# Weight loads of an 8-core two-layer decoder trunk: from SP DMAs with cast instructions to casting DMAs issued by GpSimd

## Chip, cores and metric

The kernel runs on the 8 cores of one Trainium2 chip. Every core executes the same program on its own share of the batch: one prompt of 2048 tokens and 16 sample sequences of 4 tokens. The cores exchange nothing. The metric is the device time of the slowest core in microseconds (us), as a median of runs.

## What is computed

The reference, cut to the steps that the text speaks of:

```
x -> rmsnorm -> z = h @ w_in_ab -> u, q, k, v, g
   S5 state-space mixer on u (scan over time, GLU with glu_w)
   retention on q, k, v (rotary embedding, 4 heads, chunks of 128 tokens)
   x += concat(y_s5, silu(g) * o) @ w_out_ab
x += conv_ffn(rmsnorm(x))           # w_gate, w_up, w_down, causal conv of width 3
x -> rmsnorm -> z = h @ w_in_c -> q, f, i, g      # HGRN2, 8 heads, 128x128 states
   x += (gated linear recurrence) @ w_out_c
x += conv_ffn(rmsnorm(x))
y = rmsnorm(x); every recurrent state is returned too
```

All weights come in fp32. The matmuls take bf16 operands.

## The kernel before

**Order of the work.** The program is written out in full, without loops on the chip. It runs twice over a segment of 1024 prompt tokens (`NSEG` = 2). Each segment passes load_x, the first mixer (`_mixer_ab`: the u projection, `_ret_part`, `_s5_part`, then the output projection), the FFN, the second mixer (`_mixer_c`), the FFN again, and `final`. Inside a stage the tokens stand in chunks of 512 (c = 0 and 1), and in the first segment the 64 sample tokens are a third chunk (c = 2).

**How the engines are tied together.** `Sched` (lines 39 to 186) keeps one list of instructions for each engine, in program order, and works out semaphore waits from tiles: a reader waits for the writer of its tile, a writer waits for the writer and the readers before it. An engine that waits holds up everything behind it in its own list. `barrier` (line 134) makes every engine, SP too, wait for all others; one stands at the end of every stage.

**Weights.** `load_w` (lines 344 to 352) brings a weight block of K x 128 rows and n columns into a bf16 tile. It cuts the block into pieces of 1024 fp32 words for each partition (512 KB). For each piece SP issues a DMA into one of four staging slots (`wstage`, line 453), and a cast instruction copies the slot into the bf16 tile: on ACT (ScalarE) as a rule, on DVE (VectorE) in `_mixer_c`. A slot is filled again only when its cast is done. `load_sw` (lines 1333 to 1342) does the same for a block whose two column halves are swapped, with two DMAs and one ACT cast.

**Who uses it.**
- u projection (line 920): 4 blocks of 8 x 128 x 128, two bf16 tiles in turn.
- `_ret_part`: `Wv` and `Wg` (8 x 128 x 512 each) once in a segment (lines 1328, 1329). Then, for every chunk, 8 heads (4 of q, 4 of k), each with one `load_w` and one `load_sw` (lines 1392, 1393) into the four tiles `wqk`, two heads deep. A head is 1 MB of weights.
- `_s5_part`: `gluw` once in a segment. Its B matrices have their own staging and ACT casts (line 1055), which stay.
- output projections: `wout` in one tile of 4 MB of fp32 (lines 944, 1745). The first matmul needs the whole tile.
- FFN (line 517): 22 column blocks f in groups of 6, 6, 5 and 5. `load_gu` fetches the gate and up blocks of f + 2 while f is computed (four tiles each). `load_d` fetches a group's down block (2.5 or 3 MB) at the group's start, into one of two tiles `wdt`; the tile of two groups ago is read by `phase_b`, which runs at the end of the group between. For every f and chunk POOL (GpSimd) prepares two columns of the convolution (lines 607 to 623).
- `_mixer_c`: for every chunk 8 heads; `load_head` (line 1581) fetches four blocks in the order f, v, g, q for the head after the one that is computed, into eight tiles `wts`. In each head POOL makes one small copy (`ebl`, line 1630) late in the head's chain. After the eighth head the recurrence runs over the chunk.

In the trace all instructions bear line 173, since one helper emits them. They are told apart by engine, tile and shape.

Of the kernel before, what the change touches and what calls it, by code (L numbers as in the profile page):

```python
# [13 lines left out]
KT = 8  # L14
# [9 lines left out]

ENGS = ["pe", "act", "dve", "pool", "sp"]
NDSEM = 24


class Tile:
    __slots__ = ("name", "ap", "w", "r")  # L30

    def __init__(self, name, ap=None):
        self.name = name
        self.ap = ap
        self.w = None
        self.r = {}


class Sched:

    def __init__(self, nc):
        self.nc = nc
        self.ops = {e: [] for e in ENGS}
        self.serial = {e: 0 for e in ENGS}
        self.nvc = len(ENGS) + NDSEM
        self.vc = {e: [0] * self.nvc for e in ENGS}
        self.snap = {e: [None] for e in ENGS}
        self.pe_inc = set()
        self.dsem_val = [0] * NDSEM
        self.dsem_next = 0  # L50
        self.eidx = {e: i for i, e in enumerate(ENGS)}
        self.out_dma = {}

# [47 lines left out]
        self.ops[eng].append((fn, waits, s, None))  # L101
        return tok

    def dma(self, fn, reads=(), writes=()):
        eng = "sp"
        waits = []
        for t in reads:
            if t.w is not None:
                self._need(eng, t.w, waits)
        for t in writes:  # L110
            if t.w is not None:
                self._need(eng, t.w, waits)
            for d in list(t.r.values()):
                self._need(eng, d, waits)
        k = self.dsem_next
        self.dsem_next = (k + 1) % NDSEM
        if self.dsem_val[k] > 0:
            self._need(eng, ("d", k, self.dsem_val[k]), waits)
        self.dsem_val[k] += 16
        tok = ("d", k, self.dsem_val[k])  # L120
        if reads:
            self.out_dma[k] = self.dsem_val[k]
        self.serial[eng] += 1
        s = self.serial[eng]
        for t in writes:
            t.w = tok
            t.r = {}
        for t in reads:
            t.r[("d", k)] = tok
        self.snap[eng].append(tuple(self.vc[eng]))  # L130
        self.ops[eng].append((fn, waits, s, k))
        return tok

# [12 lines left out]
    def finish(self):  # L146
        waits = []
        for e in ENGS:
            if e != "sp" and self.serial[e] > 0:
                self._need("sp", ("e", e, self.serial[e]), waits)  # L150
        for k in range(NDSEM):
            if self.dsem_val[k] > 0:
                self._need("sp", ("d", k, self.dsem_val[k]), waits)
        self.ops["sp"].append((None, waits, None, None))
# [125 lines left out]
class Prog:  # L280
# [62 lines left out]

    def load_w(self, dst, src, K, n, cast_eng="act"):
        srcv = src.rearrange("(k p) n -> p k n", p=128)
        kk = max(1, 1024 // n)
        for k0 in range(0, K, kk):
            k1 = min(K, k0 + kk)
            st = self.wstage.next()
            sv = st.ap[:, 0:(k1 - k0) * n].rearrange("p (k n) -> p k n", n=n)  # L350
            self.dma(sv, srcv[:, k0:k1, :], reads=[], writes=[st])
            self.cp(cast_eng, dst.ap[:, k0:k1, :], sv, reads=[st], writes=[dst])

    def build(self):
        nc = self.nc
        with ExitStack() as es:
            self.es = es
            self._declare_dram()
            self._alloc(es)
            self._body()  # L360
            self.sch.finish()
            sems = {e: es.enter_context(nc.semaphore("sem_" + e)) for e in ENGS}
            dsems = [es.enter_context(nc.semaphore("dsem%d" % k)) for k in range(NDSEM)]
            block = es.enter_context(nc.Block())
            self.sch.emit(sems, dsems, block)
        return nc
# [923 lines left out]
def _ret_part(self, seg, yTr):  # L1290
    nc = self.nc
# [36 lines left out]
    self.load_w(Wv, self.w_in_ab[:, 1536:2048], KT, 512)  # L1328
    self.load_w(Wg, self.w_in_ab[:, 2048:2560], KT, 512)
    wqk = Rot([ar.alloc("wqk%d" % i, [KT, 128], BF16) for i in range(4)])  # L1330
    comp = {}

    def load_sw(dst, c0):
        srcv = self.w_in_ab.rearrange("(k p) n -> p k n", p=128)
        st = self.wstage.next()
        if st.name not in comp:
            comp[st.name] = Tile(st.name + "_c")
        st2 = comp[st.name]
        sv = st.ap[:, 0:KT * 128].rearrange("p (k n) -> p k n", n=128)
        self.dma(sv[:, :, 0:64], srcv[:, :, c0 + 64:c0 + 128], writes=[st])  # L1340
        self.dma(sv[:, :, 64:128], srcv[:, :, c0:c0 + 64], writes=[st2])
        self.cp("act", dst.ap, sv, [st, st2], [dst])

    ws = [512, 512, NSMP]
    qT = ar.alloc("qT", [4, 512], BF16)
# [42 lines left out]
    for (c, c0, n) in chunks:  # L1388
        for which, base, dst in (("q", 512, qT), ("k", 1024, kT)):
            for h in range(4):  # L1390
                wn, wsw = wqk.next(), wqk.next()
                self.load_w(wn, self.w_in_ab[:, base + h * 128: base + (h + 1) * 128], KT, 128)
                load_sw(wsw, base + h * 128)
                pn, psw = self.pbank(), self.pbank()
                for k in range(KT):
                    self.mm(pn.ap[:, 0:n], wn.ap[:, k, :], self.hT[c].ap[:, k, 0:n], k == 0, k == KT - 1, [wn, self.hT[c]], [pn])
                for k in range(KT):
                    self.mm(psw.ap[:, 0:n], wsw.ap[:, k, :], self.hT[c].ap[:, k, 0:n], k == 0, k == KT - 1, [wsw, self.hT[c]], [psw])
                a, b2 = rt.next(), rt.next()
                self.tt(V, a.ap[:, 0:n], pn.ap[:, 0:n], cosT.ap[:, c0:c0 + n], ALU.mult, [pn, cosT], [a])  # L1400
                self.tt(V, b2.ap[:, 0:n], psw.ap[:, 0:n], sinT.ap[:, c0:c0 + n], ALU.mult, [psw, sinT], [b2])
                if c == 2 and which == "q":
                    self.tt(V, qs32.ap[:, h, :], a.ap[:, 0:n], b2.ap[:, 0:n], ALU.add, [a, b2], [qs32])
                    self.cp("act", dst.ap[:, h, 0:n], qs32.ap[:, h, :], [qs32], [dst])
                else:
                    self.tt(V, dst.ap[:, h, 0:n], a.ap[:, 0:n], b2.ap[:, 0:n], ALU.add, [a, b2], [dst])
# [352 lines left out]
```

How the kernel before makes its waits and increments, by code:

```python
        def run(eng):  # L162
            h = handles[eng]
            for fn, waits, s, dk in self.ops[eng]:
                for d in waits:
                    if d[0] == "e":
                        v = pe_rank[d[2]] if d[1] == "pe" else d[2]
                        h.wait_ge(sems[d[1]], v)
                    else:
                        h.wait_ge(dsems[d[1]], d[2])
                if fn is None:
                    continue
                ins = fn()
                if dk is not None:
                    ins.then_inc(dsems[dk], 16)
                elif eng == "pe":
                    if s in pe_rank:
                        ins.then_inc(sems[eng], 1)
                elif eng != "sp":
                    ins.then_inc(sems[eng], 1)
```

## Time and profile before

| | |
|---|---|
| time, median of 3 runs | 3966.26 us (3964.29 to 4041.65) |
| span of the profiled execution, slowest core | 3946.4 us |
| spans of the 8 cores | 3914.3 to 3946.4 us |
| busy: PE, DVE, ACT, POOL | 59%, 53%, 36%, 22% of the span |
| DMA queue of SP | 351.71 MB, 32.3% of what 16 DMA engines could give |

The span runs from the first to the last instruction. For the profiled execution nothing is recorded beside the span, so its span is its time as far as it is known; the median of the timed runs lies 19.9 us above it. A timeline row reads: start in us, duration in us, engine, line, operation, output <- input, count; in brackets the engine's idle time before it and what ended it. A windows row reads: the stretch, its length, then busy time and count for PE, PEld, DVE, ACT and POOL, the granted TensorE clock as a share of full speed, the DMA engines' busy share, and GB/s.

### The profile page before, as it was taken

What the parts mean: (1) busy time and instruction counts of PE and PEld (TensorE: products, weight loads), DVE (VectorE), ACT (ScalarE), POOL (GpSimd) and SP (SyncE); (2) the same over time, 40 slices, a digit from 0 to 9 for tenths busy, and PEclk for the clock granted to TensorE, in tenths of its full rate; (3) what the DMA queues carried; (4) which work ended last, traced back from release to release, by engine and by line L of the source; (5) the groups of instructions that cost most, each with busy time, mean ns of one, the idle gap of its engine ahead of it and who ended that gap; (6) DMA issues with size and microseconds to landing.
All of it is one profiled execution on the core that took longest, in us unless ns stands there. A gap on an engine that the chain in (4) does not pass through costs nothing.

```text
span 3946.4 us, 46501 instructions; the slowest of 8 cores (3914.3 to 3946.4 us)
## 1 busy us (share of the span) xinstructions
PE 2344.3 (59%) x13207; PEld 1266.9 (32%) x13207; DVE 2087.2 (53%) x3413; ACT 1409.8 (36%) x2486; POOL 853.0 (22%) x1712
## 2 busy tenths in 40 slices
PE   4555132324898676475897456132346987874996
PEld 2224021212344243362343323021222432442343
DVE  2232896922565645432665323796934656452655
ACT  4442101023643545303643344101016535453742
POOL 0001275720110021130210001175721100210210
PEclk9885555556999868557999688555568997666998
DMA  3535100002631625563630352100016418132641
GB/s 97 137 86 150 54 1 1 0 5 90 169 104 42 177 58 150 131 167 103 170 113 21 115 149 65 56 0 0 1 43 178 138 38 211 50 82 91 192 118 43
DMA packets 566113, 354.68 MB, mean 90 GB/s; under 512 B 94316, under 2 KB 538340, under 8 KB 565604
## 3 DMA queue, kind: packets, MB, share of 16 engines
q1 hardware_dynamic: 565860, 351.71, 32.3%
q8 instruction: 109, 1.79, 0.2%
q14 instruction: 144, 1.18, 0.1%
HBM read 328.60 MB, written 23.06 MB: 89 GB/s over the span
## 4 chain that ended last, share of the span: by engine, by line
PE 33%; DVE 20%; DMA 14%; ACT 12%; issue 9%; POOL 8%; SPq 3%; DVEq 1%; ACTq 0%; POOLq 0%
PE ps L173 33%; DVE arena L173 19%; ACT arena L173 11%; POOL arena L173 7%; DMA arena<-w_in_c 4%; SPq L173 3%; DMA arena<-wu 3%; DMA arena<-w_in_ab 2%; DMA arena<-hg 1%; ACT L173 1%; DMA arena<-xp 1%; DVE Shg L173 1%; DMA arena<-ret 1%; DMA arena<-w_out_ab 1%; DVEq L168 1%
## 5 line engine op out<-in xcount | busy, mean ns | idle before, releaser
L173 PE MATMUL ps<-arena 128*128 128x512 bf16 (+6 forms) x11512 | 2081.9, 340 | 1147.0 <-POOL arena L173 504.8
L173 PEld LDWEIGHTS ps<-arena 128*128 128x128 bf16 (+3 forms) x11512 | 1080.1, 117 | 2132.5 <-issue 1436.3
L173 POOL TENSOR_TENSOR arena<-arena 128x512 bf16<-128x512 f32 (+5 forms) x777 | 559.3, 737 | 664.3 <-DVE arena L173 553.5
L173 ACT CAST arena<-arena 128x1024 bf16<-128x1024 f32 (+3 forms) x472 | 450.7, 974 | 556.4 <-PE ps L173 149.4
L173 ACT COPY arena<-ps 128x2 f32<-128x2 f32 (+9 forms) x394 | 123.6, 316 | 1107.0 <-PE ps L173 1065.5
L173 DVE TENSOR_TENSOR arena<-arena 128x2 f32<-128x2 f32 (+9 forms) x701 | 402.9, 592 | 184.0 <-ACT arena L173 120.8
L173 DVE SCALAR_TENSOR_TENSOR arena<-ps,consts_sb,arena 128x511 f32<-128x511 f32 (+3 forms) x392 | 289.7, 739 | 249.5 <-ACT arena L173 230.1
L173 DVE TENSOR_TENSOR arena<-ps,arena 128x512 f32<-128x512 f32 (+2 forms) x409 | 257.8, 656 | 309.0 <-PE ps L173 201.4
L173 ACT ACTIVATE arena<-arena 128x512 f32<-128x512 f32 (+3 forms) x512 | 270.3, 544 | 331.3 <-DVE arena L173 281.4
L173 DVE TENSOR_TENSOR xT<-xT,ps 128x512 f32<-128x512 f32 (+1 forms) x400 | 236.1, 594 | 269.1 <-PE ps L173 247.3
L173 POOL COPY arena<-arena 128x2 f32<-128x2 f32 (+4 forms) x174 | 34.7, 200 | 1385.5 <-ACT arena L173 1385.5
L173 DVE SCALAR_TENSOR_TENSOR arena<-xT,consts_sb,arena 128x512 bf16<-128x512 f32 (+3 forms) x200 | 131.6, 658 | 300.2 <-ACT arena L173 281.1
L173 ACT ACTIVATE arena<-ps,consts_sb 128x512 f32<-128x512 f32 (+1 forms) x298 | 205.2, 693 | 97.1 <-PE ps L173 73.2
L173 PE MATMUL ps<-arena,onesb 128*128 128x512 bf16 (+1 forms) x233 | 93.3, 552 | 211.7 <-ACT arena L173 211.7
L173 DVE TENSOR_TENSOR arena<-arena,ps 128x512 bf16<-128x512 f32 (+2 forms) x268 | 163.1, 610 | 102.5 <-PE ps L173 95.8
L173 DVE TENSOR_TENSOR_SCAN arena<-arena 128x512 f32<-128x512 f32 (+1 forms) x168 | 200.8, 1195 | 19.0 <-ACT arena L173 5.0
L173 PE MATMUL ps<-identb,arena 128*64 128x128 bf16 (+1 forms) x664 | 79.1, 300 | 154.0 <-DVE arena L173 136.7
L173 DVE CAST arena<-arena 128x1024 bf16<-128x1024 f32 (+1 forms) x161 | 109.3, 705 | 80.2 <-DMA arena<-w_in_c 79.9
L173 POOL TENSOR_TENSOR arena<-arena,consts_sb 128x512 bf16<-128x512 bf16 (+2 forms) x33 | 35.0, 1062 | 526.6 <-DVE arena L173 245.8
L173 PE MATMUL ps<-consts_sb,arena 128*128 128x128 f32 (+6 forms) x474 | 82.9, 342 | 83.0 <-DMA arena<-xp 30.8
L173 ACT ACTIVATE arena<-ps 128x512 f32<-128x512 f32 (+5 forms) x197 | 84.5, 453 | 102.5 <-PE ps L173 97.6
L173 ACT ACTIVATE arena<-xT 128x512 bf16<-128x512 f32 (+1 forms) x200 | 110.7, 553 | 26.9 <-DMA conv_s<-arena 6.5
(51 smaller groups left out, 1115.1 us busy)
## 6 DMA issues: line engine op xcount, KB each, us to landing
arena<-w_in_c SPq DMA_DIRECT2D x160, 512.0 KB, 6.9
arena<-wg SPq DMA_DIRECT2D x88, 512.0 KB, 5.5
arena<-wu SPq DMA_DIRECT2D x88, 512.0 KB, 6.1
arena<-wd SPq DMA_DIRECT2D x88, 512.0 KB, 4.4
arena<-w_in_ab SPq DMA_DIRECT2D x64, 512.0 KB, 6.6
arena<-w_in_ab SPq DMA_DIRECT2D x80, 256.0 KB, 6.2
arena<-xp SPq DMA_DIRECT2D x16, 512.0 KB, 3.7
arena<-w_out_ab SPq DMA_DIRECT2D x16, 512.0 KB, 5.2
```

Source lines behind the costliest of these rows:

```text
L168: h.wait_ge(sems[d[1]], v)
L173: ins = fn()
```

## The change

`load_w` issues one DMA on GpSimd's queue, from the fp32 weight in DRAM to the bf16 tile, for the whole block. `load_sw` issues two such DMAs, one for each half. No staging slot and no cast instruction is used for weights any more. The DMAs of GpSimd get 16 semaphores of their own, used in turn. Everything that such a DMA has to wait for is now waited for on GpSimd, in GpSimd's program order.

```diff
+NPSEM = 16
...
-    def dma(self, fn, reads=(), writes=()):
-        eng = "sp"
+    def dma(self, fn, reads=(), writes=(), eng="sp"):
...
-        k = self.dsem_next
-        self.dsem_next = (k + 1) % NDSEM
+        if eng == "sp":
+            k = self.dsem_next
+            self.dsem_next = (k + 1) % NDSEM
+        else:
+            k = NDSEM + self.psem_next
+            self.psem_next = (self.psem_next + 1) % NPSEM
         if self.dsem_val[k] > 0:
             self._need(eng, ("d", k, self.dsem_val[k]), waits)
...
     def load_w(self, dst, src, K, n, cast_eng="act"):
         srcv = src.rearrange("(k p) n -> p k n", p=128)
-        kk = max(1, 1024 // n)
-        for k0 in range(0, K, kk):
-            k1 = min(K, k0 + kk)
-            st = self.wstage.next()
-            sv = st.ap[:, 0:(k1 - k0) * n].rearrange("p (k n) -> p k n", n=n)
-            self.dma(sv, srcv[:, k0:k1, :], reads=[], writes=[st])
-            self.cp(cast_eng, dst.ap[:, k0:k1, :], sv, reads=[st], writes=[dst])
+        self.sch.dma(partial(self.nc.gpsimd.dma_start, out=dst.ap[:, 0:K, :], in_=srcv), [], [dst], eng="pool")
...
     def load_sw(dst, c0):
         srcv = self.w_in_ab.rearrange("(k p) n -> p k n", p=128)
-        st = self.wstage.next()
...
-        self.dma(sv[:, :, 0:64], srcv[:, :, c0 + 64:c0 + 128], writes=[st])
-        self.dma(sv[:, :, 64:128], srcv[:, :, c0:c0 + 64], writes=[st2])
-        self.cp("act", dst.ap, sv, [st, st2], [dst])
+        self.sch.dma(partial(self.nc.gpsimd.dma_start, out=dst.ap[:, :, 0:64], in_=srcv[:, :, c0 + 64:c0 + 128]), [], [dst], eng="pool")
+        self.sch.dma(partial(self.nc.gpsimd.dma_start, out=dst.ap[:, :, 64:128], in_=srcv[:, :, c0:c0 + 64]), [], [dst], eng="pool")
```

## Rows read from the trace of the kernel before

**Rows 1.** The page: busy time by engine, and the chain that ended last.
```profile
PE 2344.3 (59%) x13207; PEld 1266.9 (32%) x13207; DVE 2087.2 (53%) x3413; ACT 1409.8 (36%) x2486; POOL 853.0 (22%) x1712
...
PE 33%; DVE 20%; DMA 14%; ACT 12%; issue 9%; POOL 8%; SPq 3%; DVEq 1%; ACTq 0%; POOLq 0%
```

**Rows 2.** Windows: two S5 stretches, four with weight loads.
```profile
400.00:895.00 495.00, 126.34 (x944) 93.42 (x944) 361.06 (x513) 50.81 (x108) 244.69 (x356) 0.52 0.04 12
2481.00:2922.00 441.00, 111.86 (x802) 81.76 (x802) 343.58 (x475) 39.79 (x77) 241.71 (x344) 0.52 0.06 19
92.00:112.00 20.00, 0.00 (x0) 0.00 (x0) 0.00 (x0) 8.82 (x9) 0.00 (x0) 0.50 0.93 255
2304.00:2340.00 36.00, 30.47 (x122) 11.55 (x121) 15.26 (x22) 15.67 (x15) 5.62 (x5) 0.93 0.92 223
1307.00:1395.00 88.00, 60.60 (x264) 25.95 (x264) 56.46 (x83) 52.52 (x92) 3.43 (x9) 0.89 0.92 239
895.00:911.00 16.00, 0.00 (x0) 0.00 (x0) 0.00 (x0) 8.19 (x8) 0.00 (x0) 0.50 0.75 262
```

**Rows 3.** Groups by form: the casts, and POOL's largest elementwise instructions (mean ns).
```profile
L173 ACT CAST arena<-arena 128x1024 bf16<-128x1024 f32 x412 | 421.8, 1041 | 503.3 <-PE ps L173 149.4 <-DMA arena<-w_in_ab 104.4 <-DMA arena<-wg 90.3
L173 DVE CAST arena<-arena 128x1024 bf16<-128x1024 f32 x160 | 109.1, 708 | 80.2 <-DMA arena<-w_in_c 79.9 <-issue 0.2
L173 POOL TENSOR_TENSOR arena<-Shg,arena 128x1024 f32<-128x1024 f32 x32 | 61.1, 1909 | 0.6
L173 POOL TENSOR_TENSOR arena<-arena 128x512 bf16<-128x512 f32 x289 | 407.9, 1437 | 224.0 <-DVE arena L173 218.8 <-DMA hg_p<-Shg 5.0
```

**Rows 4.** Instructions on wg and w_in_c: SP's issue (ns min/median/max), landing.
```profile
L173 SPq DMA_DIRECT2D arena<-wg x88: 367/378/2043, 945.7 to 3836.1; - x88
...
DMA to landing us min/median/max: 4.2/6.9/9.1
```

**Rows 5.** Timeline, retention heads, first two passes: ACT's casts, PE.
```profile
113.74 1.04 ACT L173 CAST arena<-arena 128x1024 bf16<-128x1024 f32 x1 [1.16 <-DMA arena<-w_in_ab]
...
150.77 1.05 ACT L173 CAST arena<-arena 128x1024 bf16<-128x1024 f32 x1 [1.73 <-DMA arena<-w_in_ab]
...
206.62 15.68 PE L173 MATMUL ps<-arena 128*128 128x512 bf16 x64 [1.77 <-ACT arena L173]
...
239.96 1.04 ACT L173 CAST arena<-arena 128x1024 bf16<-128x1024 f32 x1 [0.91 <-DMA arena<-w_in_ab]
```

**Rows 6.** Timeline of PE and POOL inside the FFNs: group boundaries, one f.
```profile
1061.77 37.62 PE L173 MATMUL ps<-arena 128*128 128x512 bf16 x230 [9.52 <-DVE arena L173]
...
3060.05 60.59 PE L173 MATMUL ps<-arena 128*128 128x512 bf16 x280 [1.03 <-DVE arena L173]
...
3060.11 0.18 POOL L173 COPY arena<-arena 128x2 f32<-128x2 f32 x1 [2.73 <-ACT arena L173]
...
3062.68 0.19 POOL L173 TENSOR_TENSOR arena<-arena 128x1 f32<-128x1 f32 x1
```

**Rows 7.** Timeline of POOL's small copies and ACT in the second mixer.
```profile
3290.23 0.19 POOL L173 COPY arena<-arena 128x8 f32<-128x8 f32 x1 [91.94 <-ACT arena L173]
...
3337.02 1.08 ACT L173 ACTIVATE arena<-ps 128x512 f32<-128x512 f32 x2
...
3343.72 0.19 POOL L173 COPY arena<-arena 128x8 f32<-128x8 f32 x1 [8.39 <-ACT arena L173]
3352.30 0.19 POOL L173 COPY arena<-arena 128x8 f32<-128x8 f32 x1 [8.38 <-ACT arena L173]
```

**Rows 8.** Timeline of ACT and PE where an FFN starts.
```profile
2963.86 1.04 ACT L173 CAST arena<-arena 128x1024 bf16<-128x1024 f32 x1 [35.31 <-DMA arena<-wg]
...
2970.20 5.67 ACT L173 ACTIVATE arena<-xT 128x512 bf16<-128x512 f32 x8
...
952.24 2.21 ACT L173 CAST arena<-arena 128x1024 bf16<-128x1024 f32 x2
...
1005.14 7.50 PE L173 MATMUL ps<-arena 128*128 128x512 bf16 x40 [7.62 <-DVE arena L173]
```

More of the change, by code:

```diff
@@ L44, in __init__ @@
         self.serial = {e: 0 for e in ENGS}
-        self.nvc = len(ENGS) + NDSEM
+        self.nvc = len(ENGS) + NDSEM + NPSEM
         self.vc = {e: [0] * self.nvc for e in ENGS}
@@ L48, in __init__ @@
         self.pe_inc = set()
-        self.dsem_val = [0] * NDSEM
+        self.dsem_val = [0] * (NDSEM + NPSEM)
         self.dsem_next = 0
+        self.psem_next = 0
         self.eidx = {e: i for i, e in enumerate(ENGS)}
@@ L122, in dma @@
             self.out_dma[k] = self.dsem_val[k]
-        self.serial[eng] += 1
-        s = self.serial[eng]
+        s = None
+        if eng == "sp":
+            self.serial[eng] += 1
+            s = self.serial[eng]
+            self.snap[eng].append(tuple(self.vc[eng]))
         for t in writes:
@@ L129, in dma @@
             t.r[("d", k)] = tok
-        self.snap[eng].append(tuple(self.vc[eng]))
         self.ops[eng].append((fn, waits, s, k))
@@ L150, in finish @@
                 self._need("sp", ("e", e, self.serial[e]), waits)
-        for k in range(NDSEM):
+        for k in range(NDSEM + NPSEM):
             if self.dsem_val[k] > 0:
@@ L362, in build @@
             sems = {e: es.enter_context(nc.semaphore("sem_" + e)) for e in ENGS}
-            dsems = [es.enter_context(nc.semaphore("dsem%d" % k)) for k in range(NDSEM)]
+            dsems = [es.enter_context(nc.semaphore("dsem%d" % k)) for k in range(NDSEM + NPSEM)]
             block = es.enter_context(nc.Block())
@@ L1330, in _ret_part @@
     wqk = Rot([ar.alloc("wqk%d" % i, [KT, 128], BF16) for i in range(4)])
-    comp = {}
     def load_sw(dst, c0):
         srcv = self.w_in_ab.rearrange("(k p) n -> p k n", p=128)
-        st = self.wstage.next()
[L1336 to L1339, printed above, removed]
-        self.dma(sv[:, :, 0:64], srcv[:, :, c0 + 64:c0 + 128], writes=[st])
-        self.dma(sv[:, :, 64:128], srcv[:, :, c0:c0 + 64], writes=[st2])
-        self.cp("act", dst.ap, sv, [st, st2], [dst])
+        self.sch.dma(partial(self.nc.gpsimd.dma_start, out=dst.ap[:, :, 0:64], in_=srcv[:, :, c0 + 64:c0 + 128]), [], [dst], eng="pool")
+        self.sch.dma(partial(self.nc.gpsimd.dma_start, out=dst.ap[:, :, 64:128], in_=srcv[:, :, c0:c0 + 64]), [], [dst], eng="pool")
     ws = [512, 512, NSMP]
```

## Prediction

> **What bounds the kernel now.** I read the page first. PE is the busiest engine with 59% of the span and the largest part of the chain, 33%; ACT, which does most of the casts, is busy 36% and holds 12% of the chain, DMA 14%, POOL 8% [rows 1]. So no engine is full, and what the casts are worth depends on the stage. The windows say where weights move at all: the two S5 stretches, 936 us together, run at a DMA share of 0.04 and 0.06, so nothing there can change. Where a stage loads weights, the DMA engines run at a share of 0.75 to 0.93 and 223 to 262 GB/s, PE, ACT and DVE below that [rows 2]. These stretches wait for the transfer, and the casts stand in its shadow.
>
> The change takes away 404 ACT casts (412 in the group less the 8 of S5's B matrices) of 1041 ns, 421 us, and 160 DVE casts of 708 ns, 113 us [rows 3]. It also takes 604 DMAs off SP and puts 490 on POOL, which must generate them in order with its own work. The question is how much of the 534 us lay on the path, and what a DMA costs POOL.
>
> **The price that no row shows.** POOL issues no DMA in this trace. Let d be POOL's time for one DMA of 1024 rows (128 partitions by 8), the form of 472 of the 490. Low end: SP issues the same rows in 0.37 us [rows 4]. High end: POOL steps through 512 elements of a two-input instruction in 1437 ns, 2.8 ns a step; with one step for the read and one for the write of each row, 1024 x 2 x 2.8 = 5.7, with 0.2 to start 5.9 us [rows 3]. I take one pass of 1024 steps, POOL's 1909 ns instruction, on top of SP's issue: d = 1.91 + 0.37 = 2.28 us. It is nearest to that row, because writing descriptors is a loop over 1024 rows. For what a cast does to the transfer I take nothing: reads stay the same rows, writes are halved. Bounds: a tenth less time, and twice the time (the rival below).
>
> **Part by part, at d = 2.28.**
>
> *Retention heads* (5 passes of 8 heads). A head needs three such DMAs. Now it costs (150.77 - 113.74) / 7 = 5.3 us in the first pass; a later pass, with four heads loaded ahead through tiles and staging, takes from 206.62 to 241.0, 34.4 us [rows 5]. PE's own work is 16 matmuls of 216 ns (60.59 / 280), 3.5 us [rows 6]. Afterwards POOL is the slowest: 3d and 0.1 for its waits = 6.9 us. Only two heads can be loaded ahead, and each load waits on POOL until PE has freed a tile. A pass is then 3.5 (first head) + 6.84 + 3 (landing of the third head) + 5 x 6.9 = 48 us, 13.6 more. Five passes: +68.
>
> *Second mixer* (28 head intervals of the prompt, 7 of the samples). POOL's small copies come every 8.87 us ((3352.30 - 3290.23) / 7), and never faster than 8.57 (8.38 + 0.19) [rows 7]. DVE's casts, 2.8 us a head, are hidden but for those 0.3. Afterwards the load for head i+2 is queued on POOL behind the copy of head i. Copy to copy two heads later: three DMAs generated 6.84, landing 4.2 - 0.4 = 3.8 [rows 4], 8 matmuls 1.7, ACT from the second exponential to the copy 6.2 (3343.72 - 3337.02 - 0.5), 18.5 us for two heads, 9.3 for one; POOL alone, 4d + 0.3 = 9.4, so 9.4. That is +0.55 x 28 = +15. The 7 sample intervals, now 7.7 on the same copies, go to 9.4: +12. At three chunk starts the second head's load now waits for POOL's last step of the recurrence, +5 each, +14. At the two stage starts DVE casted two heads before it did anything for the first; without that -4 each, -8. Together +33.
>
> *FFN* (4 of them). At its start ACT casts the first four blocks, waiting for DMA, before the rmsnorm: it is held until 2970.20, while without them it would start at the barrier near 2960, -10.3; in the first segment the casts run from 952.24 to 958.8, -6.5. Then six casts of the down block hold the first ACT work on f; PE fills its eight PSUM banks and stops 7.6 us in the first segment [rows 8], next to nothing in the second. 2 x (6.5 + 7) + 2 x 10.5 = -48. Inside, PE sets the pace: 32 x 0.216 = 6.9 us an f, and the casts cost it nothing. POOL's new load, 2d + 2.8 for its convolution columns (3060.11 to 3062.87) [rows 6] = 7.4, is above that, but `phase_b` gives 20 us in each group in which POOL only waits; this cover lasts until d = 2.66, beyond which each 1 us of d costs some 190 us over the 16 groups. At a boundary ACT's down casts now stop PE for 9.5 us in the worst case (1061.77) and 1 us in the mildest [rows 6]; over three boundaries the second segment loses 6, the first 16. Afterwards `load_d` waits on POOL for `phase_b`, without the 2 MB that staging had brought ahead, and the next f's blocks queue behind it: 0.75d + 4 MB at 250 GB/s + 1.5 for landing = 19.2 us, less the 13.8 of two f's already loaded and 1.7 since the gate block is first: 3 to 4 us for 6 blocks, about 2 for 5; 7.6 an FFN. 4 x 7.6 - 2 x (16 + 6) = -13. Together -61.
>
> *The rest.* Output projections: the same transfer, 14 us at full rate, with d ahead in place of a last cast behind, +1.3 x 4 = +5. `Wv` and `Wg`: two DMAs in place of eight, transfer-bound at 0.93 [rows 2], +3 for both segments. The u projection loses a cast and gains a later load: 0. `gluw` and S5: 0, POOL is idle when it is issued.
>
> Sum: 68 + 33 - 61 + 8 = +48 us on the profiled 3946.4, 1.2%. The median of the timed runs lies 19.9 above that span; I carry this over: 3966 + 48 = 4014 us.
>
> The same sum at other d. At 0.37 the heads keep to the transfer's 4.7 and 8.57: -15 - 25 - 60 - 4 = -104, 3862 us. At 1.2: -3 - 10 - 60 + 1 = -72, 3894. At 3: 134 + 152 + 3 + 12 = +301, 4267. At 5.9 every loading stage runs at POOL's pace (17.8 us a retention head, 23.9 a mixer head): 395 + 620 + 545 + 30 = +1590, 5556. Within 2% (79 us, about what a measurement of this kernel can tell from no change) means d between 1.1 and 2.4.
>
> **Rivals.**
>
> *Generation is cheap* (d below 1.1): 3862 to 3887, faster by 2 to 2.6%. For it: SP's 0.37. Against it: a small POOL instruction on 128x2 already takes 0.18 [rows 6], and a DMA names 1024 rows. The Trainium skill speaks for it: "DMA: Bandwidth & Descriptors", Anatomy of one DMA, says that many descriptors can be emitted before their generation adds to the cost, and puts the first byte of a GpSimd DMA at about 1 us against 0.6 for SP's. By the difference, an estimate from that page, d would be 0.8 and the time near 3880; no run here has such a DMA yet.
>
> *POOL becomes the bound of every loading stage* (d from 3 upward), the slower side: 4267 at 3, 5556 at 5.9. It decides from d = 2.66, where the FFN's cover ends too. For it: POOL's 2.8 ns steps [rows 3]. Against it: its other forms are quicker.
>
> *The cast slows the transfer to half*: 2 MB for a mixer head would take 17.4 us in place of 8.7 (239 GB/s) [rows 2], a retention head 9.4; a 6-block FFN group would move 9.4 MB in 79 us against PE's 62. 131 + 349 + 187 + 88 = +755, 4721. It decides from 10% slower on, since the loading stretches stand at a share of 0.9. For it: nothing in the trace; against it: the written bytes are halved.
>
> *The casts are hidden anyway, and so is POOL's work*: that is the forecast's neighbourhood, -72 to +79. A further rule speaks against the change. The Trainium skill, "SBUF — State Buffer", SBUF: two separate sides, says that GpSimd can't write descriptors while DVE holds their shared port in its fast copy modes. The change itself removes DVE's 160 copies of that kind; what is left on DVE in these stages reads PSUM or two tensors, so I give this no term.
>
> **How the numbers follow.** The forecast's case, d between 1.1 and 3 with an unslowed transfer, has 0.55, its own range 3887 to 4267; of this 0.36 lies under d = 2.4, within 2%, and 0.19 above. Cheap generation 0.18, faster. Generation above 3 us 0.14 and a slowed transfer 0.13 are both slower. That makes faster 0.18, same 0.36, slower 0.46. The predicted time is the first case's 4014. For the range I leave out the upper half of the third case (d above 4.5) and the tails, 0.2 in all: 3862 to 4721.
>
> **What would show it.** DMA instructions on POOL: their length is d, and their count 490. If 2.3 us: retention heads every 6.9 us, small copies every 9.4 us, PE unbroken inside the FFN groups, rmsnorm 6 to 10 us earlier at each FFN's start, S5 stretches unchanged at 495 and 441 us. Copies back at 8.57 would show the cheap rival; POOL busy without gaps in the FFN the dear one; a landing time twice that of [rows 4] with POOL idle the slowed transfer. The prediction fails if d is far off, if POOL's DMAs don't queue in order with its compute, or if the staging slots bring more ahead than I see.

## The result and the profile after

The changed kernel takes 3987.64 us in the median of 21 runs; the kernel before took 3976.16 us in the 21 runs beside it. The ratio is 1.0031, 95% interval 1.0020 to 1.0043. That is 12 us more: no change by the 2% bound, but a sure small loss. The forecast was +48. The ratio leaves out executions in which half of the chip ran some per cent longer at a lower granted clock; the medians hold them.

12 us is what is left of two large numbers. Core 7 is the slowest of the profile before; the table sets its stages beside the same core's after. A stage runs from one marked DMA of SP's queue to the next (the loads of `s_sp` and `conv`, the stores of `conv_s`, `s5im_p`, `conv_p`, `hg_p` and `y_p`), as their starts stand in the timeline. So an output projection lies at the end of the S5 and mixer stages in the first segment, and at the start of the FFN stages in the second.

| stage, core 7 | before, us | after, us | change | forecast |
|---|---|---|---|---|
| to S5 in both segments (u projection, `Wv`, `Wg`, retention; in the second also the first segment's `final`) | 400.1 + 335.2 | 446.5 + 376.4 | +87.6 | +71 |
| S5 (in the first segment with the output projection) | 545.3 + 430.2 | 542.4 + 427.9 | -5.2 | +5 (all outputs) |
| FFN, four times (in the second segment with the output projection ahead) | 325.3 + 319.3 + 323.1 + 325.2 | 283.8 + 282.9 + 304.4 + 304.7 | -117.1 | -61 |
| second mixer (in the first segment with its output projection) | 556.2 + 338.2 | 586.3 + 354.8 | +46.7 | +33 |
| final | 32.5 | 33.0 | +0.5 | 0 |
| sum | 3930.7 | 3943.2 | +12.5 | +48 |

That core 7 comes to +12.5, next to the timed +12, is partly chance. As a mean of all eight cores of the same two executions, the rows change by +97, -1, -108, +38 and +1 us, +27 in sum: one core differs from another by 10 to 20 us. The two large terms and the mixer's stand well above that.

The page of after, its slowest core: busy time, the chain, and the DMA queue of GpSimd ("software_dynamic"; packets, MB, share of 16 engines).

```profile
PE 2351.0 (59%) x13207; PEld 1270.7 (32%) x13207; DVE 1983.9 (50%) x3253; ACT 1025.5 (26%) x2082; POOL 1288.6 (32%) x2202
...
q0 software_dynamic: 503456, 147.88, 36.6%
...
PE 42%; DMA 16%; DVE 15%; ACT 9%; POOL 8%; issue 8%; DVEq 0%; ACTq 0%; SPq 0%; POOLq 0%
```

ACT lost 384 us of busy time and DVE 103 [rows 1], and PE's part of the chain rose from 33% to 42%. Groups by form, core 7, POOL's DMAs: the mean of one is the d of the prediction.

```profile
L180 POOL DMA_DIRECT2D arena<-w_in_c x160 | 140.6, 901 | 162.1 <-DVE arena L180 150.1 <-issue 11.9
L180 POOL DMA_DIRECT2D arena<-w_in_ab x132 | 116.2, 891 | 499.0 <-DMA arena<-w_in_ab 201.9 <-ACT arena L180 187.1 <-PE ps L180 89.4
...
L180 POOL DMA_DIRECT2D arena<-w_out_ab x2 | 1.9, 962 | 21.5 <-DMA s5im_s<-arena 19.2 <-DMA s5im_p<-arena 2.3
...
L180 POOL DMA_DIRECT2D arena<-glu_w x2 | 1.6, 816 | 29.0 <-ACT arena L180 29.0
```

d is 0.89 to 0.96 us for 1024 rows, not 2.28, and 0.82 for the 512 rows of `glu_w`. The second row holds the surprise: POOL stood 201.9 us waiting for a DMA of `w_in_ab`, ahead of its next DMA of `w_in_ab`. The prediction has 0.1 us a head for POOL's waits. Timeline, core 7, POOL in the first pass of retention heads, and the landing times of that stretch:

```profile
107.12 2.62 POOL L180 DMA_DIRECT2D arena<-w_in_ab  x3 [17.90 <-DMA arena<-w_in_ab]
114.91 2.63 POOL L180 DMA_DIRECT2D arena<-w_in_ab  x3 [5.17 <-DMA arena<-w_in_ab]
...
DMA to landing us min/median/max: 3.4/5.3/5.8
```

Three DMAs in 2.63 us, then 5.17 us of idleness until one has landed: 7.8 us a head, where [rows 5] gave 5.3. The wait sits between the two halves of a swapped block. `Sched.dma` makes a writer wait for the last writer of its tile, and both halves write tile `dst`. Before, the second half went to a stand-in of its own (`st2` in `comp`, in the diff's removed lines) and waited for nothing.

POOL in the second mixer, core 7, first chunk:

```profile
1354.04 0.19 POOL L180 COPY arena<-arena 128x8 f32<-128x8 f32 x1 [11.19 <-ACT arena L180]
1354.61 3.50 POOL L180 DMA_DIRECT2D arena<-w_in_c  x4 [0.38 <-issue]
1362.62 0.19 POOL L180 COPY arena<-arena 128x8 f32<-128x8 f32 x1 [4.51 <-ACT arena L180]
1363.18 3.51 POOL L180 DMA_DIRECT2D arena<-w_in_c  x4 [0.38 <-issue]
1375.26 0.19 POOL L180 COPY arena<-arena 128x8 f32<-128x8 f32 x1 [8.57 <-ACT arena L180]
1375.83 3.50 POOL L180 DMA_DIRECT2D arena<-w_in_c  x4 [0.38 <-issue]
1383.84 0.19 POOL L180 COPY arena<-arena 128x8 f32<-128x8 f32 x1 [4.51 <-ACT arena L180]
```

Copies come in pairs, 8.57 us and then mostly 11 to 13 us apart, where the chunk of [rows 7] had 8.6 to 9.5. Each load of the next-but-one head starts right behind a copy, as the prediction said, and POOL is idle at least 4.5 us between.

PE's first matmul of the rmsnorm ahead of an FFN, core 7: before in the first and the second segment, then after in the second.

```profile
964.58 3.39 PE L173 MATMUL ps<-arena,onesb 128*128 128x512 bf16 x8 [12.70 <-ACT arena L173]
...
2976.01 3.57 PE L173 MATMUL ps<-arena,onesb 128*128 128x512 bf16 x8 [17.06 <-ACT arena L173]
```

```profile
2998.50 3.57 PE L180 MATMUL ps<-arena,onesb 128*128 128x512 bf16 x8 [6.71 <-ACT arena L180]
```

The first FFN, core 7: PE's timeline after, then windows: the matmuls before (985 to 1265) with two slices around a stop, and the matmuls after (1022 to 1267).

```profile
1001.39 3.57 PE L180 MATMUL ps<-arena,onesb 128*128 128x512 bf16 x8 [6.19 <-ACT arena L180]
...
1021.71 60.30 PE L180 MATMUL ps<-arena 128*128 128x512 bf16 x384
1082.20 184.75 PE L180 MATMUL ps<-arena 128*128 128x512 bf16 x1200 [0.19 <-DMA arena<-wg]
```

```profile
985.00:1265.00 280.00, 255.12 (x1589) 119.63 (x1587) 177.49 (x389) 135.95 (x263) 44.00 (x216) 0.95 0.39 110
1045.00:1055.00 10.00, 7.25 (x48) 3.33 (x46) 2.03 (x7) 6.55 (x8) 0.00 (x0) 1.00 0.54 152
1055.00:1065.00 10.00, 3.23 (x8) 1.20 (x9) 4.31 (x9) 5.90 (x12) 2.03 (x10) 0.57 1.04 267
```

```profile
1022.00:1267.00 245.00, 244.81 (x1585) 119.30 (x1584) 176.89 (x389) 81.64 (x201) 82.83 (x257) 1.00 0.55 59
```

PE no longer stops inside [rows 6, 8]: its idle time goes from 24.9 to 0.2 us. Its busy time for the same matmuls falls too, from 255.1 to 244.8 us, as the granted clock goes from 0.95 to 1.00 of full speed (2.4 GHz). The 0.95 is a mean over the two levels, 1.00 and 0.50: of the 10 us slices of the window before, those from 1015 to 1055 stand at 1.00, and the next, with most of a stop of 9.52 us [rows 6], at 0.57.

### The profile page after: what moved, and what is told of

It is laid out like the page before. It is cut to its first block, busy times and chain, and to the rows that moved or that the text cites. A ratio compares the mean times of both kernels' runs of the same rounds, so it can differ in the third digit from the quotient of the medians.

```text
span 3977.0 us, 44590 instructions; the slowest of 8 cores (3949.4 to 3977.0 us)
## 1 busy us (share of the span) xinstructions
PE 2351.0 (59%) x13207; PEld 1270.7 (32%) x13207; DVE 1983.9 (50%) x3253; ACT 1025.5 (26%) x2082; POOL 1288.6 (32%) x2202
## 3 DMA queue, kind: packets, MB, share of 16 engines
q0 software_dynamic: 503456, 147.88, 36.6%
q1 hardware_dynamic: 60580, 55.98, 4.7%
## 4 chain that ended last, share of the span: by engine, by line
PE 42%; DMA 16%; DVE 15%; ACT 9%; POOL 8%; issue 8%; DVEq 0%; ACTq 0%; SPq 0%; POOLq 0%
PE ps L180 42%; DVE arena L180 14%; ACT arena L180 8%; POOL arena L180 8%; DMA arena<-w_in_ab 6%; DMA arena<-w_in_c 3%; DMA arena<-hg 1%; ACT L180 1%; DMA arena<-xp 1%; DVE Shg L180 1%; DMA arena<-wg 1%; DMA arena<-w_out_ab 1%; DMA arena<-w_out_c 1%; DMA arena<-ret 1%; DMA y_p<-arena 1%
## 5 line engine op out<-in xcount | busy, mean ns | idle before, releaser
L180 POOL DMA_DIRECT2D arena<-w_in_ab x132 | 116.4, 892 | 516.5 <-DMA arena<-w_in_ab 221.1
L180 POOL DMA_DIRECT2D arena<-w_in_c x160 | 140.6, 901 | 161.3 <-DVE arena L180 149.3
L180 ACT CAST arena<-ps 128x512 bf16<-128x512 f32 (+2 forms) x77 | 39.7, 519 | 373.8 <-PE ps L180 373.8
```

The lines of the kernel that those rows point to most:

```text
L180: ins = fn()
```

## Experiments

All are edits of the changed kernel. Ratios are to the kernel before, run beside them, with 95% intervals; us are worked out with 3966.

**The halves apart.** Each half of the swapped block gets a token of its own.

```diff
+    comp = {}
     def load_sw(dst, c0):
+        if dst.name not in comp:
+            comp[dst.name] = Tile(dst.name + "_c")
...
-        self.sch.dma(..., in_=srcv[:, :, c0:c0 + 64]), [], [dst], eng="pool")
+        self.sch.dma(..., in_=srcv[:, :, c0:c0 + 64]), [], [comp[dst.name]], eng="pool")
+        return comp[dst.name]
```

> The changed kernel, but the two half loads of the column-swapped retention block carry a token of their own each, so that the second no longer waits on POOL for the landing of the first; PE waits for both. Theory A (the wait between the halves costs the retention its 100 us: 2.63 us for three DMAs and 5.3 us of waiting make the 8.0 us of a head): heads come every 5 us or so, the generation of 2.63 us being hidden under the transfer of 1 MB, about 4 us; five passes of eight heads win 80 to 105 us against the changed kernel, and the time falls to about 3890, 2% under the kernel before. Theory B (retention lost because the staging slots had brought four heads ahead where two tiles pairs now allow two, and because POOL's own work of the recurrence stands ahead of the loads): the heads stay near 8 us and the time moves by less than 20 us.

Measured: 0.9754 (0.9738 to 0.9771), -98 us, which is 110 under the changed kernel. The stages to S5 fall by 58.3 and 48.9 us on core 7, to 388.2 and 327.5, under those of before. POOL in the same pass:

```profile
116.61 2.73 POOL L180 DMA_DIRECT2D arena<-w_in_ab  x3 [1.90 <-PE ps L180]
120.17 2.62 POOL L180 DMA_DIRECT2D arena<-w_in_ab  x3 [0.83 <-PE ps L180]
```

POOL now waits for PE to free a tile, and the loads of the pass's last six heads go out between 113.83 and 142.76, 4.8 us a head. The wait between the halves is shown as the retention's loss, all of it: what is won beyond the 87.6 us, some 20, is what the change without that wait is worth there.

**Retention back on SP.** `Wv`, `Wg` and the heads' blocks use the old `load_w` and `load_sw`.

> The changed kernel with the retention's loads alone (Wv, Wg, the blocks of the heads) back on SP's queue through staging and ACT's casts. Measures the retention's term by itself: if the stage tables are right that it lost 46 to 68 us in the first and 46 to 51 us in the second segment, the time falls by about 100 us, to 3885 to 3890. By the sum of the prediction (+68 and +3) it would fall by 71. Beside the run with the halves apart it tells what of the loss is the wait (equal: all of it; that run slower by 20 us or more: look-ahead matters as well).

Measured: 0.9844 (0.9812 to 0.9875), -62 us, which is 74 under the changed kernel: near the prediction's 71 and short of the 100 of the stage tables. But the stages to S5 (390.0 and 329.3 us on core 7) win 104, as the stage tables had it, and are within 2 us of those with the halves apart. The difference lies in the FFN of the second segment, whose code is that of the changed kernel: 319 and 338 us on core 7 at a granted clock of 0.90 and 0.84, where the changed kernel has 304 and 305 at 0.93 and 0.92. On cores 0, 1, 4 and 5 of the same execution those FFNs take 304 to 305 us too. So only the stages are read from this run: once the wait is gone, casting loads are no slower than staged loads in the retention. As a mean of the eight cores they are 10 us faster (712 against 722).

**The second mixer's heads two ahead.** Twelve tiles for eight, in the staging slots' space.

```diff
-    nxt_w = load_head(0)
+    pend = [load_head(0), load_head(1)]
...
-        wq, wf, wv, wg = nxt_w
-        if wi + 1 < len(work):
-            nxt_w = load_head(work[wi + 1][3])
+        wq, wf, wv, wg = pend.pop(0)
+        if wi + 2 < len(work):
+            pend.append(load_head(work[wi + 2][3]))
```

> The changed kernel, but the second mixer loads its heads two ahead, not one, into twelve tiles, not eight (the four new ones lie in the staging slots that no load uses now). Theory A (the mixer lost 35 to 45 us because a load is generated only after the copy two heads before, and its landing of 7 us then stands on the path): small copies come every 8.6 us again without the long intervals of 11 to 14 us, and the time falls by 35 to 50 us. Theory B (the mixer lost because casting DMAs land more slowly, or POOL's DMAs delay its copies): the long intervals stay, less than 10 us.

Measured: 0.9905 (0.9871 to 0.9939), 50 us under the changed kernel. The two mixer stages of core 7 take 553.8 and 331.5 us, 9 less than before in sum. Copies:

```profile
1357.22 0.19 POOL L180 COPY arena<-arena 128x8 f32<-128x8 f32 x1 [4.51 <-ACT arena L180]
...
1365.80 0.19 POOL L180 COPY arena<-arena 128x8 f32<-128x8 f32 x1 [4.50 <-ACT arena L180]
...
1374.37 0.19 POOL L180 COPY arena<-arena 128x8 f32<-128x8 f32 x1 [4.51 <-ACT arena L180]
```

Every 8.57 us, the floor of [rows 7]. The loss was the loop of copy, load and landing, with a head loaded only one ahead; casting DMAs as such cost the mixer nothing.

**Down blocks back.** `load_d` alone uses the old `load_w`, with ACT's casts.

> The changed kernel with the down blocks alone of the FFN back on SP's queue through staging and ACT's casts; gate and up blocks stay on POOL. The FFN won 105 us in the stage tables where the prediction said 61 (starts 48, inside 13). Theory A (the starts are the part that the gate and up casts held, 6.5 us in the first segment's two and 10.3 in the second's two, some 34 us; the rest, some 70, is PE's stalls at the down casts): this run loses 60 to 75 us against the changed kernel. Theory B (as the prediction had it, a small gain inside): it loses 13 to 30 us.

**Gate and up blocks back.** `load_gu` alone uses the old `load_w`.

> The changed kernel with the FFN's gate and up blocks alone back on SP's queue with ACT's casts; the down blocks stay on POOL. The run with the down blocks alone put back lost only 16 us against the changed kernel (0.4%). Theory A (the gate and up casts cost nearly all of it, at the starts and inside): this run loses 75 to 90 us. Theory B (the stalls inside come from both kinds of cast meeting on ACT at a group's start, so that either being gone is enough): only the starts are lost, 34 us and up to 15 beside.

Measured: down blocks 1.0071 (1.0051 to 1.0091), 16 us over the changed kernel; gate and up 1.0148 (1.0129 to 1.0167), 46 over. Together 62, where the change won 117: the other 55 us are lost only when both kinds of cast are there, and taking either kind away wins them. In both expectations theory B came true: 16 us of 13 to 30, and the starts with little beside. The stages of core 7 say where. With gate and up back, the segments lose differently: 7.3 and 6.7 us in the first, 17.8 and 18.7 in the second. PE in the second segment of that run:

```profile
3010.45 3.57 PE L180 MATMUL ps<-arena,onesb 128*128 128x512 bf16 x8 [24.64 <-ACT arena L180]
...
3035.27 226.31 PE L180 MATMUL ps<-arena 128*128 128x512 bf16 x1040 [1.97 <-DVE arena L180]
```

The second segment's loss is the start, where PE waits 24.6 us for the rmsnorm, 17.9 more than in the changed kernel; after the start its 1040 matmuls run unbroken, though ACT casts two blocks an f again. With the down blocks back the stages lose 9.2 and 11.9 us in the first segment, 0.9 and 1.0 in the second.

**FFN alone.** Retention and second mixer on SP as before; the rest as changed.

> The change made in the FFN, the u projection, the output projections and the S5 gate alone: retention and second mixer back on SP's queue with their casts. If the stage tables are right that the FFN won about 105 us and the u projection and output projections some 10, the ratio to the kernel before is 0.970 to 0.974. By the prediction's terms (FFN -61, output projections +5) it would be 0.986.

Measured: 0.9696 (0.9675 to 0.9717), -121 us. As the table said. The FFN stages of core 7 hold 111 us of it, not far from twice the prediction's FFN term.

**The price taken.** The kernel with the halves apart, with one more POOL instruction ahead of each load.

```diff
+    def slow(self):
+        t = self.wstage.tiles[3]
+        self.tt("pool", t.ap[:, 0:560], t.ap[:, 0:560], t.ap[:, 0:560], ALU.mult, [t], [t])
...
+        self.slow()
         self.sch.dma(partial(self.nc.gpsimd.dma_start, ...), [], [dst], eng="pool")
```

> The kernel with the halves apart, and ahead of every weight load on POOL one more POOL instruction (a product of 560 elements on a scratch tile, estimated at 1.4 us from the 1.26 us of 512 elements), so that a load occupies POOL for about 2.28 us, the price the prediction took. It tests the prediction's terms at its own price. If they were right: heads of the retention every 6.9 us, small copies of the second mixer every 9.4 us, FFN still unbroken, a ratio to the kernel before of 1.012. If what the runs so far showed is added (mixer on the loop of copy, generation and landing, so that each 1.38 us more for four loads counts once in two heads; FFN keeps its 105): retention +68, mixer +115, FFN -95, a ratio of 1.02. If the cover inside the FFN ends earlier than at 2.66 us: 1.03 or more.

Measured: 0.9940 (0.9921 to 0.9959), -24 us. The added instruction is shorter than I estimated; a load occupies POOL for 2.02 us (1321.04 to 1323.06):

```profile
1319.81 0.19 POOL L180 COPY arena<-arena 128x8 f32<-128x8 f32 x1 [3.00 <-ACT arena L180]
1319.97 1.11 POOL L180 TENSOR_TENSOR arena<-arena 128x560 f32<-128x560 f32 x1
1321.04 0.94 POOL L180 DMA_DIRECT2D arena<-w_in_c  x1
1322.00 1.13 POOL L180 TENSOR_TENSOR arena<-arena 128x560 f32<-128x560 f32 x1
1323.06 0.94 POOL L180 DMA_DIRECT2D arena<-w_in_c  x1
...
1329.13 0.19 POOL L180 COPY arena<-arena 128x8 f32<-128x8 f32 x1 [1.08 <-ACT arena L180]
...
1339.71 0.19 POOL L180 COPY arena<-arena 128x8 f32<-128x8 f32 x1 [2.34 <-ACT arena L180]
```

At that d the prediction's sum, taken along the line from -72 at 1.2 to +48 at 2.28, is +19. The heads of the retention do what its term says: they come every 6.1 us (matmul runs at 119.56, 125.69, 131.90), 3d. On core 7 the second pass, from its first head to its first `identb` matmul, takes 48.4 us, 8.3 more than before, where the formula has 43.4 less 34.4, 9.0. But the first pass of the segment loses only 3.5 and starts 8.4 us earlier, so the stages to S5 lose 14.8 us and not the 45 of five passes. The FFN keeps 98.8 of its 117.1 us; the kernel with the halves apart keeps 113.7. The 15 us go in the first segment, where PE now stops for 0.2 to 1.9 us in most f of the first two groups; in the second it runs unbroken. The mixer hardly notices: 19.9 us from 1319.81 to 1339.71 for two heads, and 20.0 in the median of all prompt heads on core 7, where the same kernel without the added instruction has 20.3.

**Both mends, then more look-ahead.**

> The changed kernel with both mends: the half loads of the retention's swapped blocks with tokens of their own, and the second mixer's heads loaded two ahead. If the two losses are separate (2.77% and 1.26% of the time in the runs before, each against the changed kernel), they add up: a ratio to the kernel before of 0.962 to 0.965, some 3815 to 3830 us. If the transfer or POOL's queue were what both give back elsewhere, the sum would be smaller: 0.97 or more.

Measured: 0.9652 (0.9637 to 0.9668), -138 us. Near the sum of both (110 and 50 off +12 make -148); 10 us are not accounted for, about as much as one core differs from another.

```diff
-    wqk = Rot([... for i in range(4)])
+    wqk = Rot([... for i in range(4)] + [four more tiles in the staging slots])
```

> The kernel with both mends, and eight tiles in place of four for the retention's blocks (the four new ones lie in the staging slots), so that four heads can be loaded ahead, as the staging slots and tiles of the kernel before did together. With two pairs of tiles the heads came every 4.6 us in the second pass, near what 1 MB takes at 255 GB/s (4.1 us). If the transfer sets the pace, nothing changes: within 8 us of the kernel with both mends (ratio 0.963 to 0.967). If the look-ahead does, each pass starts with four heads loaded and the five passes win 30 to 45 us: 0.955 to 0.958.

Measured: 0.9580 (0.9538 to 0.9623), -167 us. My first theory fell: look-ahead counts, 28 us of it. PE in the second pass, core 7:

```profile
198.01 34.07 PE L180 MATMUL ps<-arena 128*128 128x512 bf16 x148
```

The pass starts with four heads loaded, and PE runs through it without a stop.

**The next pass's loads spread over the recurrence.**

> As the kernel with eight tiles, and each of the four recurrence steps of a pass, behind its first POOL instruction, puts the loads of one head of the next pass on POOL, so that they no longer stand behind the whole recurrence. If the loads of the next pass are held by POOL's order (they start only with the last step, at 181 us where PE wants them from 190 on), three passes start with four heads loaded and win 6 to 9 us each against the run with eight tiles alone: 20 to 25 us, a ratio of 0.958 or so. If generation on POOL delays the recurrence by as much, there is no gain.

Measured: 0.9573 (0.9546 to 0.9599), not to be told from the run before. The forecast 20 to 25 us are not there: the two stages to S5 take 687 us as a mean of the eight cores, where the run before has 686. On core 7, from the last `Sretb` matmul of one pass to the first of the next, the two runs take 42.2 to 42.3 us in either segment, and the recurrence of the first pass takes 39.0 and 38.9. So nothing was delayed either; the second pass ran without a stop already, and its loads had not held it. The last two are the fastest versions, 4.2% under the kernel before and 4.5% under the changed one.

## Why the prediction was right or wrong

The sign and the range held; the forecast of +48 did not, and its parts less than its sum. Against their forecasts, the retention came out 17 us dearer, the mixer 14 dearer, S5 and the outputs 10 cheaper and the FFN 56 cheaper. By the steps:

- **The price d.** Taken at 2.28 us from the row it seemed nearest to, a POOL pass of 1024 steps; measured 0.90. Generation is no pass over rows: 512 rows cost 0.82. The nearest row was SP's 0.37 [rows 4] with a higher fixed part. The cheap rival, to which I gave 0.18, named this case, d below 1.1. The Trainium skill's "DMA: Bandwidth & Descriptors", Anatomy of one DMA, with the two first-byte figures of its Specifications, had led to an estimate of 0.8 us: the trace comes near it, with 0.90. The rival's time of 3862 to 3887 us is near what the kernel gives with the halves apart, 0.9754 of 3966 or 3869, but that is luck. Along the prediction's line between 0.37 and 1.2, its parts at 0.9 are some -7 (heads), -15 (mixer), -60 (FFN) and -1; measured there on core 7 are -20, +31, -114 and -3.
- **Retention heads: this step failed.** I forecast +68 from POOL as the slowest, 3d a head. The loss is there, +87.6 with what stands around it, but not by POOL's work: at 0.90 that is 2.7 us a head and hidden. It is the second half load waiting on POOL for the landing of the first, 5.2 us a head: the term "0.1 for its waits" is the one that failed. I costed 490 DMAs and did not ask of each what it waits for; the removed `st2` stood in the diff. Without the wait the stages are 20 us faster than before. The size was off too: I priced all five passes as later ones, while the first of a segment took 5.3 us a head already.
- **FFN: mis-sized, -61 against -117.** The starts are nearly exact: PE's wait for the rmsnorm went from 12.70 to 6.19 us in the first FFN of the first segment (forecast -6.5) and from 17.06 to 6.71 in that of the second (-10.3). The idle time won inside is close as well: 24.7 us in the first FFN, forecast 7 + 16. Two things were off. First, a cost of 7.6 an FFN, 30 in all, for `load_d` waiting on POOL, which is not there. At the start of the first FFN's third group the down, gate and up blocks are issued from 1134.54 on and the last lands at 1147.3, 12.8 us later, where my formula gives 17 for five blocks; the two f's in stock last 15.5. Second, I counted stalls by their idle time alone. Their removal also brought the granted clock from 0.95 to 1.00, which took 10.3 us off PE's busy time in the first FFN and 5.5 in the second. The rest is small: the two output projections that these stages hold start some 4 us sooner together. That the cover lasts to d = 2.66 is not shown: at 2.02, where POOL's 2d + 2.8 is still under PE's 6.9 us an f, the first segment's FFNs already lose 17 us against the kernel with the halves apart, and the second's nothing.
- **Second mixer: +33 against +46.7, the right loop with a mis-sized landing.** The loop of copy, load, landing, matmuls, ACT and copy was right, and so was the cause, a load queued behind the copy. That the sums lie near each other is luck. On core 7 the 28 prompt intervals alone lose 47.5 us (10.5 us a head, 294.5 in sum against 247.0), where I had 9.4 a head and +15; the rest of the stages, for which I had +18, comes to nothing. I took the landing as 4.2 us, the shortest of [rows 4]; the median there is 6.9, and 8.1 in the changed kernel. And I let the four landings follow generation, so that the loop would shrink with d; the cheap sum had -25 here. It doesn't: in the kernel with the halves apart, loads generated in 3.5 us land after 7.5 us in the median; with the added instruction, generated in 8.1 us, after 5.6. What is generated earlier waits longer for its landing, and the loop keeps its 20 us.
- **Slowed transfer: false.** PE's first matmul of the first output projection came 16.3 us after the first issue before (894.97 to 911.30 on core 7), and comes 13.5 us after it now (942.04 to 955.52). For the same 4 MB, cast included, nothing is slower, and the +5 for the output projections had the wrong sign.
- **POOL as the bound: false.** In the changed kernel POOL is busy 32% of the span.
- The S5 stretches stayed, as forecast. The rule of "SBUF — State Buffer" in the Trainium skill (SBUF: two separate sides), on DVE holding a port that GpSimd needs for descriptors, had no term and leaves no mark: all 160 of POOL's DMAs on `w_in_c` last 0.88 to 0.95 us. No run here put fast DVE copies beside them, so it stays untested.

So +48 came from a wrong price (which raised it), a missed wait (which lowered it), and an FFN sized at half, the largest miss. Three of the four terms had the right sign; only the FFN's starts and stalls and the mixer's loop were right for their reasons. What stays open: the 10 us between both mends and their sum, and why either kind of cast alone leaves PE nearly unbroken in the first segment's FFN, which I read from stages and did not take apart further.

## What to carry to other kernels

When loads move to a compute engine's queue, ask of every DMA what it waits for there, before asking what it costs: a tile written by two DMAs needs two tokens, or the second waits for the landing of the first with everything behind it. Count what staging had loaded ahead, and give that depth back as tiles: here it was worth 50 us in one stage and 28 in another. And size a stall's removal by the clock too, not by its idle time alone.

## What the runs showed of the hardware that was not expected

- A GpSimd DMA occupied POOL for 0.82 us when it named 512 rows, 0.93 for 640, 0.87 for 768 and 0.88 to 0.96 for 1024 (medians of the forms on core 7), whether 0.125 or 2 MB landed in the tile.
- Generating four loads of 512 KB in 8.1 us in place of 3.5 cost the loop that waits for them nothing, 20.0 us for two heads against 20.3: the landing time gave it back.
- The queues' MB count written bytes. SP's queue moved 351.71 MB before and moves 55.98 now; the difference, 295.73, is twice the 147.88 MB of GpSimd's queue, which writes the same weights as bf16. So GB/s of before and after can't be set side by side.
- Where short stalls left PE in the first FFN, the mean granted clock rose from 0.95 to 1.00 and the same matmuls took 4% less.
